# A hybrid decoder step: the mask of each attention block's older half on GpSimd instead of VectorE

## The diff under test

The mask of the older half (`s % 2 == 0`) is issued on GpSimd, at the same place of the modelled schedule; the mask of the younger half stays on VectorE. Each has its own semaphore, and the first matmul pair of a block waits for GpSimd's, the second for VectorE's.

```diff
 def scores(line, t, s):
     line.pe(0.31, "sc", t, s)
     line.on("ACT", line.now + 0.25, "sc", t, s)
-    line.on("DVE", line.now + 1.45, "mk", t, s)
+    if s % 2 == 0:
+        line.on("POOL", line.now + 1.45, "mkp", t, s)
+    else:
+        line.on("DVE", line.now + 1.45, "mk", t, s)
...
-                    pe.wait_ge(s_mk, n)
+                    pe.wait_ge(s_mkp if pc == 0 else s_mk, (n + 1) // 2)
...
                 elif kind == "mk":
-                    t, u, n = step[1], step[2], nth[step]
-                    pt = PT[(n - 1) % 2][:].rearrange("p h (c q) -> p (h c) q", c=4)
-                    m = mask_c if u % 2 == 1 else mask_f if n == 1 else mask_p
-                    dve.wait_ge(s_ex, n)
-                    h.tensor_tensor(out=pt, in0=pt, in1=m.unsqueeze(1).to_broadcast([128, 8, 128]),
+                    pt = PT[1][:].rearrange("p h (c q) -> p (h c) q", c=4)
+                    dve.wait_ge(s_ex, 2 * nth[step])
+                    h.tensor_tensor(out=pt, in0=pt, in1=mask_c.unsqueeze(1).to_broadcast([128, 8, 128]),
                                     op=ALU.mult).then_inc(s_mk, 1)
...
+                elif kind == "mkp":
+                    n = nth[step]
+                    pt = PT[0][:].rearrange("p h (c q) -> p (h c) q", c=4)
+                    m = mask_f if n == 1 else mask_p
+                    pool.wait_ge(s_ex, 2 * n - 1)
+                    h.tensor_tensor(out=pt, in0=pt, in1=m.unsqueeze(1).to_broadcast([128, 8, 128]),
+                                    op=ALU.mult).then_inc(s_mkp, 1)
```

More of the change, by code:

```diff
@@ L517, in build_program @@
                                               sem("dT_made"), sem("dfix_step"))
+        s_mkp = sem("mask_before_done")
         s_sc, s_ex, s_mk, s_pv = sem("scores_filled"), sem("exp_made"), sem("mask_done"), sem("pv_filled")
```

## What the kernel has to compute

```python
rel = q_pos[:, None] - k_pos[None, :]
valid = (rel >= 0) & (rel <= WINDOW) & (k_pos[None, :] >= 0)
s = jnp.where(valid, s, NEG_INF)
sink = jnp.broadcast_to(sinks.astype(jnp.float32).reshape(N_KV_HEADS, GROUP, 1, 1),
                        s.shape[:-1] + (1,))
p = jax.nn.softmax(jnp.concatenate([s, sink], axis=-1), axis=-1)[..., :-1]
return jnp.einsum('bkgqs,bskd->bqkgd', p.astype(v.dtype), v)
```

## The kernel as it stood

| what | value |
|---|---|
| median of 3 runs | 324.43 us (324.35 to 325.02) |
| the profiled execution's own time | 324.1 us |
| its span, slowest core | 322.6 us |
| TensorE matmul busy | 259.6 us, 80% |
| ScalarE busy | 167.4 us, 52% |
| VectorE busy | 154.7 us, 48% |
| GpSimd busy | 79.1 us, 25% |
| all 32 masks on VectorE (L923) | 28.6 us, mean 894 ns |
| GpSimd pooling sums, first step (L1030) | 16 of 128x527, mean 1,121 ns |

### Its profile

The page is one execution under the profiler, slowest core; times in us unless marked ns, Lnnn a source line. Parts: engine busy times, 40 slices in busy tenths (PEclk is TensorE's granted clock), DMA queues, the critical chain, the costliest instruction groups (busy, mean ns, idle before and its releaser), DMA issues.

```text
span 322.6 us, 5043 instructions; the slowest of 8 cores (319.3 to 322.6 us)
## 1 busy us (share of the span) xinstructions
PE 259.6 (80%) x1619; PEld 119.7 (37%) x1619; DVE 154.7 (48%) x230; ACT 167.4 (52%) x281; POOL 79.1 (25%) x85
## 2 busy tenths in 40 slices
PE   0132699867399899997897989997999989988894
PEld 0121354323153345443453434343443334332342
DVE  0244221174515575238878435216866544157743
ACT  1245044576547776287376553258576654453310
POOL 8000048710001476000112562000012770003110
PEclk9999999969869999999999998999999999999999
DMA  6999969999595200018610030024340040044486
GB/s 160 201 231 186 170 111 206 234 164 223 120 251 94 113 2 2 0 18 273 240 71 6 0 130 3 0 73 132 132 133 0 0 148 4 2 132 130 144 285 223
DMA packets 15480, 38.28 MB, mean 119 GB/s; under 512 B 5967, under 2 KB 6511, under 8 KB 15407
## 3 DMA queue, kind: packets, MB, share of 16 engines
q1 hardware_dynamic: 8207, 29.80, 31.4%
q0 software_dynamic: 7248, 8.16, 17.8%
HBM read 37.44 MB, written 11.21 MB: 151 GB/s over the span
## 4 chain that ended last, share of the span: by engine, by line
PE 46%; ACT 16%; issue 10%; DVE 9%; DMA 8%; POOL 7%; SPq 1%; DVEq 1%; ACTq 0%; POOLq 0%
PE B L599 25%; PE B L667 7%; DMA xb<-xh 7%; ACT hn L757 3%; ACT PT L825 3%; POOL pta L1030 3%; PE B L594 2%; DVE PT L923 2%; PE BDEN L646 2%; PE BS L630 2%; ACT rden L830 2%; POOL ptb L1030 2%; DMA xr<-xh 2%; DVE hn L853 2%; ACT L760 2%
## 5 line engine op out<-in xcount | busy, mean ns | idle before, releaser
L599 PE MATMUL B<-hT,win 128*128 128x512 bf16 (+1 forms) x552 | 133.8, 393 | 4.7 <-DMA win<-w_in 2.7
L599 PEld LDWEIGHTS B<-hT,win 128*128 128x128 bf16 x552 | 53.1, 101 | 71.3 <-issue 19.4
L1041 POOL TENSOR_TENSOR mixT<-rden,sga 128x512 bf16<-128x512 f32 x16 | 20.8, 1298 | 161.2 <-DVE rden L937 161.1
L667 PE MATMUL B<-wout,mixT 128*128 128x512 bf16 x256 | 59.3, 380 | 0.0
L825 ACT ACTIVATE PT<-BS 128x1024 bf16<-128x1024 f32 x32 | 32.6, 1018 | 17.1 <-PE BS L630 17.1
L946 DVE TENSOR_TENSOR ysb<-B,xr 128x512 f32<-128x512 f32 (+1 forms) x34 | 23.1, 685 | 31.7 <-PE B L667 26.2
L923 DVE TENSOR_TENSOR PT<-PT,cstb 128x1024 bf16<-128x1024 bf16 x32 | 28.6, 894 | 18.3 <-ACT PT L825 18.2
L562 PE MATMUL B<-cstb,hn 128*128 128x128 bf16 (+1 forms) x144 | 12.7, 240 | 29.6 <-DVE hn L853 28.9
L853 DVE SCALAR_TENSOR_TENSOR hn<-xb,st,nwb_s 128x1024 bf16<-128x1024 f32 (+1 forms) x18 | 23.0, 1280 | 25.0 <-ACT st L763 14.6
L667 PEld LDWEIGHTS B<-wout,mixT 128*128 128x128 bf16 x256 | 23.8, 98 | 29.4 <-issue 3.4
L1030 POOL TENSOR_TENSOR pta<-uT 128x527 f32<-128x527 f32 x16 | 17.9, 1121 | 62.8 <-ACT uT L794 58.1
(11 more groups left out here) (102 smaller groups left out, 259.7 us busy)
## 6 DMA issues: line engine op xcount, KB each, us to landing
xb<-xh SPq DMA_DIRECT2D x17, 512.0 KB, 7.7
xr<-xh SPq DMA_DIRECT2D x16, 512.0 KB, 4.8
y<-ysb SPq DMA_DIRECT2D x16, 512.0 KB, 3.1
win<-w_in POOLq DMA_DIRECT2D x9, 512.0 KB, 29.0
wout<-w_out POOLq DMA_DIRECT2D x8, 256.0 KB, 11.9
nks<-ck SPq DMA_DIRECT2D x1, 1016.0 KB, 13.4
nvs<-cv SPq DMA_DIRECT2D x1, 1016.0 KB, 18.1
nwb_s<-nwb SPq DMA_DIRECT2D x1, 512.0 KB, 8.3
```

The costliest lines, as they stand in the source:

```text
L599: ins = h.matmul(bank[:, 0:T], win[:, j, k, :], H[:, k, 0:T], start=(k == 0), stop=(k == 7))
L667: ins = h.matmul(bank[0:rows, :], mx[:, m, b * 128:b * 128 + rows], wout[:, m, nh * 512:(nh + 1) * 512], start=(m == 0), stop=(m == 7))
L1041: h.tensor_tensor(out=mixT[t % 2][:, 0:4, b * 128:(b + 1) * 128], in0=rden[:].rearrange("p (c q) -> p c q", c=4), in1=sga[:, :, b * 128:(b ...
```

## Forecast, written ahead of the run

TensorE's fixed instruction order was taken as the bound, a late mask costing only where a weighted sum waits. 324.4 us less 1.5 us in the last tile, middle tiles even, gave 322.9 us, range 320.5 to 326.0.

## Measured

New time over old: 1.0128, so slower.

The kernel after takes 329.09 us (median of 4 runs, 326.84 to 330.27) against 324.66 us before; the ratio is 1.0128, with a 95% interval of 1.0071 to 1.0184. The forecast was 322.9 us.

What follows compares the result with a forecast made beforehand.

Steps and rivals of the forecast that it cites:

- The likeliest case: Last tile: VectorE's younger mask runs in the gap before GpSimd's gate, removing most of TensorE's wait; 1.5 us gained.
- The count of four blocks at 0.37 us: Last tile: TensorE's 0.37 us wait for the younger mask, taken for four blocks, gives the 1.5 us gain.
- Gains and losses even in the middle tiles: Middle tiles: mask ends near 161.15, weighted sum starts at 161.10; VectorE has 0.7 us less per block; net zero.
- The other side: Sixteen weighted sums each wait about 0.2 us for a 3.2 us or queued mask: 327.6 us; slower given 0.24.
- VectorE and GpSimd exclude each other: Last tile: VectorE's younger mask, begun 0.08 us after GpSimd's multiplication, ended 0.55 us after it, read as mutual exclusion.
- The forecast's 2.6 us at most: One moved 128x1024 mask on GpSimd, estimated at twice the 1,298 ns of a 128x512 row.

## Review

### Why the prediction was wrong

The main cause of the slowdown is one of the sixteen moved masks, that of the last attention block of the third tile. On GpSimd it takes 2.1 us and stands ahead of two pooling sums and of a gate multiplication; VectorE's difference of those sums comes later for it and holds up the softmax's denominator sum behind it in VectorE's queue; ScalarE's queue hands that on, with a square behind the denominator's logarithm and exponential; and TensorE's wait for that square grows from 0.95 to 2.29 us, whereupon its granted clock falls to half. This adds 3.02 us on every core (29.13 to 32.15 us between two marks of TensorE's order). With this mask alone moved, the kernel took 328.2 us, 1.0107 of the kernel before; with it alone put back, 324.52 us, 0.9986 (0.9962 to 1.0011).

- **The likeliest case, 1.5 us gained in the last tile: wrong.** The forecast let VectorE's younger mask run in a gap between the moved mask, put at 2.6 us, and GpSimd's gate multiplication. There was no gap: in the tile's last two blocks the moved mask took 2.13 us, the gate followed at once, VectorE's mask was ready at just that moment and still lost, and TensorE's wait was 0.41 us where it had been 0.37. The last tile took 39.10 us instead of 38.74; 0.28 us of that lie in its second block, where the gate began 0.26 us after the moved mask had ended, for a reason that no run shows. The mechanism exists: in the second tile, VectorE's mask was ready 0.45 us before the moved one ended, went first, and a wait of 0.20 us disappeared. With fifteen masks moved, the same happened in the last tile's third block, where the moved mask happened to begin 0.3 us late. So the gain rested on one duration that was taken 0.5 us too long; that block suggests that a mask some 0.3 us longer would have brought it. The count of four blocks at 0.37 us was off too: before, the waits were 0.13, 0.84, 0.37 and 0.37 us, and only by luck is their sum near the 1.5 us.
- **Gains and losses even in the middle tiles: the step that failed.** It looked only at whether a weighted sum would wait for its mask. None of those in the block that costs the time did. The work that stood behind the mask in GpSimd's queue was left out, as was what waits for that work in VectorE's and ScalarE's. For the other blocks the step held as a sum: from the first tile's second score matmuls to the third tile's last block it took 156.7 us before and 156.9 after; of the times from one pair of score matmuls to the next, three grew by 0.3 us each and three shrank by 0.16 to 0.38 us.
- **The other side, 327.6 us with a mask of 3.2 us or one that queues behind a pooling sum: near in time, wrong in cause.** In the block that costs the time the pooling sums queued behind the mask, not the mask behind them, and the loss is one of 3 us, not sixteen of 0.2. That its time came near is luck.
- **No term for the clock: 1.73 us missing.** With nine useless matmuls laid into TensorE's wait, the clock stayed at 1.00 and the stretch took 30.42 us instead of 32.15. So more than half of the loss in that stretch is TensorE running at the 1.2 GHz level afterwards. The Trainium skill, "TensorE: Matmul & The Clock Gate", section "What's actually happening", describes this as a default state that is throttled and that activity releases; the rows agree, with 0.50 after the wait without the extra matmuls and 1.00 with them.
- **VectorE and GpSimd exclude each other: right.** In the last tile after, VectorE's mask took 1.79 us, against 0.69 us when GpSimd was idle, and ended 0.55 us behind the gate. The Trainium skill, "SBUF — State Buffer", section "Who interferes with whom", says that a VectorE instruction with two SBUF inputs contends with a GpSimd instruction that reads SBUF, and one with at most one SBUF input does not. The trace agrees on both: in the same block, while the moved mask ran, VectorE's product with an input in PSUM took its usual 0.69 us.

That VectorE's queue carries the delay was tried by itself. With all masks moved and only the difference of the pooling sums put behind the denominator sum, the stretch took 29.45 us and the kernel 325.78 us.

What stays open: the interval of the result (1.0071 to 1.0184) is wide, and its middle is over the 3.6 us that lie in the three stretches (0.2 up to the third tile's last block, 3.02 in the one stretch, 0.36 in the last tile). On the median core the score matmuls of the third tile's last block came 1.05 us later than before, but three kernels with the same instructions up to there (the change, the one with VectorE's order altered, and the one with matmuls in the wait) had 1.05, 1.75 and 0.28 us. Of that, 0.20 to 0.26 us in each of them lie behind the first tile's second score matmuls. The rest lies ahead of them and varies from run to run, and I do not put it down to the masks.

### What to carry to other kernels

When an instruction moves to an engine with time to spare, follow not only who needs its result, but also what now stands behind it there, and what stands behind the consumers of that in their own queues. Look for the one place of the schedule where such a chain reaches TensorE; fifteen copies whose effects cancel say nothing about the sixteenth. Where a wait of TensorE grows, check the granted clock of the stretch behind it before the cost is written down as the wait alone.

### What the runs showed of the hardware that I had not expected

A wait of 2.29 us in TensorE's order was followed by half the clock on every core, and after waits of 0.95 and 1.28 us at the same place the clock stayed at 1.00. With useless matmuls in it, the long wait cost 1.7 us less than when it was left idle. A bf16 mask of 128x1024 took 2.13 us on GpSimd (2.84 us in two of sixteen), where undisturbed on VectorE it took 0.69 us: three times as long. The forecast's 2.6 us at most, scaled up from the gate's 1.3 us for half the elements, was too long for fourteen of the masks and too short for two. Who goes first, VectorE's mask or GpSimd's next instruction, hung on little: in the last tile VectorE lost when its row began 0.01 us before the moved mask ended (306.26 against 306.27) and 0.03 us behind the next GpSimd row, and with fifteen masks moved it went first in one block where it was ready 0.31 us before (296.78 against 297.09). TensorE's wait there disappeared, and that last tile took 38.21 us, less than the 38.74 before. That block's mask had begun 0.3 us later than the others do after their exponentials: a start that no run explains decided a block's time by 0.55 us.
